# Two row stages of a decoder step as four 32-column matmuls side by side

**Profiler page.** How to read it: one execution, slowest core, us unless ns; L and a number is a source line. 1 busy time by engine, 2 the same in 40 slices (tenths; PEclk the granted TensorE clock), 3 DMA queues, 4 the chain that set the end, 5 groups by cost and what they waited for, 6 DMA issues and landing times.

```text
span 434.0 us, 7360 instructions; the slowest of 8 cores (431.6 to 434.0 us)
## 1 busy us (share of the span) xinstructions
PE 401.7 (93%) x2410; PEld 217.5 (50%) x2424; DVE 237.7 (55%) x409; ACT 181.8 (42%) x323; POOL 117.7 (27%) x157
## 2 busy tenths in 40 slices
PE   0269999999999999999999999999999999999993
PEld 0244745444555665555555555554555555444441
DVE  0252665567788896943232322323327567788885
ACT  0616746887533333333222222221212222577775
POOL 1310640266810962200322212141113232300000
PEclk9997999999999999999999999999999999999998
DMA  8999996759994240093070000069720231397344
GB/s 166 213 294 339 237 166 120 185 67 153 179 157 63 32 69 2 0 138 57 3 102 2 0 2 0 2 87 164 175 111 0 72 124 54 74 302 310 149 164 173
DMA packets 28057, 51.07 MB, mean 118 GB/s; under 512 B 1522, under 2 KB 18290, under 8 KB 28004
## 3 DMA queue, kind: packets, MB, share of 16 engines
q0 software_dynamic: 17744, 18.88, 31.6%
q1 hardware_dynamic: 10132, 31.46, 22.4%
q10 hardware_dynamic: 144, 0.26, 0.2%
HBM read 60.65 MB, written 9.28 MB: 161 GB/s over the span
## 4 chain that ended last, share of the span: by engine, by line
PE 78%; DMA 6%; DVE 5%; POOL 4%; issue 4%; ACT 2%; DVEq 0%; POOLq 0%; ACTq 0%
PE pbk L365 39%; PE pbk L544 11%; PE pbk L516 6%; PE pbk L521 6%; DMA w_scale<-w_ada 6%; PE pbk L463 5%; PE pbk L441 4%; DVE psw L713 2%; PE pbk L528 1%; PE pbk L536 1%; DVE apool L722 1%; PE pbk L503 1%; PE pbk L452 1%; PE pbk L399 1%; POOL psumT L994 1%
## 5 line engine op out<-in xcount | busy, mean ns | idle before, releaser
L1021 POOL TENSOR_TENSOR mergedT<-sma,smb 128x412 bf16<-128x412 bf16 (+1 forms) x40 | 41.9, 1049 | 141.8 <-DVE smb L883 141.8
L880 DVE TENSOR_TENSOR sma<-pbk,sma 128x412 bf16<-128x412 f32 (+1 forms) x40 | 23.5, 588 | 98.3 <-PE pbk L516 97.4
L365 PE MATMUL pbk<-hT,w_ma 128*128 128x412 bf16 (+1 forms) x320 | 62.4, 338 | 0.0
L365 PE MATMUL pbk<-hT,w_mb 128*128 128x412 bf16 (+1 forms) x320 | 62.4, 337 | 0.0
L645 ACT ACTIVATE sma<-pbk 128x412 bf16<-128x412 f32 (+1 forms) x40 | 20.6, 515 | 95.7 <-PE pbk L365 95.5
L544 PE MATMUL pbk<-w_out,mergedT 128*128 128x512 bf16 x250 | 54.9, 379 | 0.3
L365 PEld LDWEIGHTS pbk<-hT,w_ma 128*128 128x128 bf16 x320 | 31.0, 98 | 25.2 <-issue 0.9
L365 PEld LDWEIGHTS pbk<-hT,w_mb 128*128 128x128 bf16 x320 | 31.2, 97 | 24.7
L544 PEld LDWEIGHTS pbk<-w_out,mergedT 128*128 128x128 bf16 x256 | 25.0, 98 | 30.1
L441 PE MATMUL pbk<-hT,w_a 128*128 128x512 bf16 (+1 forms) x156 | 31.8, 356 | 3.1 <-DVE w_a L761 1.6
L516 PE MATMUL pbk<-sga,w_bab 128*128 128x412 bf16 (+1 forms) x160 | 34.5, 337 | 0.0
(11 more groups left out here) (155 smaller groups left out, 539.5 us busy)
## 6 DMA issues: line engine op xcount, KB each, us to landing
xin<-xp SPq DMA_DIRECT2D x8, 512.0 KB, 16.1
xhi<-xp SPq DMA_DIRECT2D x8, 512.0 KB, 17.8
w_f<-w_out SPq DMA_DIRECT2D x2, 2048.0 KB, 11.3
xlo<-xp SPq DMA_DIRECT2D x8, 512.0 KB, 9.7
yp<-xhi SPq DMA_DIRECT2D x8, 512.0 KB, 5.8
yp<-xlo SPq DMA_DIRECT2D x7, 512.0 KB, 2.6
w_scale<-w_ada POOLq DMA_DIRECT2D x2, 1024.0 KB, 21.9
wa_f<-w_in SPq DMA_DIRECT2D x2, 1024.0 KB, 25.5
```

What stands on the lines that cost most here:

```text
L365: ins = e.matmul(bk[:, 0:c1 - c0], w[:, k, j * 128:(j + 1) * 128], hT[:, k, c0:c1], start=k == 0, stop=k == 7)
L880: e.tensor_tensor(sma[n % 3][:, 0:w], bk[:, 0:w], sma[n % 3][:, 0:w], ALU.mult).then_inc(s("t1"), up("t1", (i, p)))
L1021: e.tensor_tensor(mergedT[:, i, c0:c1], sma[n][:, 0:c1 - c0], smb[n][:, 0:c1 - c0], ALU.add).then_inc(s("merged"), up("merged", (i, p)))
```

**Timings so far.**

| | before |
|---|---|
| timed runs, median | 435.65 us |
| profiled execution, span of the slowest core (core 0) | 434.0 us |
| profiled execution, spans of the 8 cores | 431.6 to 434.0 us |
| PE busy | 401.7 us, 93% of the span |
| DVE busy | 237.7 us, 55% |
| ACT busy | 181.8 us, 42% |
| POOL busy | 117.7 us, 27% |

**Reference program.**

```python
def layer(x, c, prefix, pos0, w_ada, b_ada, norm_gain, w_in, ..., w_branch_a, w_branch_b, w_out):
    mod = jax.nn.silu(c) @ w_ada + b_ada
    shift, scale, gate = jnp.split(mod, 3, axis=-1)
    h = rmsnorm(x, norm_gain) * (1.0 + scale[:, None]) + shift[:, None]
    z = h @ w_in
    ...
    merged = jax.nn.sigmoid(ma) * (ya @ w_branch_a) + jax.nn.sigmoid(mb) * (yb @ w_branch_b)
    x = x + gate[:, None] * (merged @ w_out)
```

**Change tried.** Both stages keep their 16 matmuls of 512 columns. Before, the eight of one column half followed each other into rows 0 to 16 of one bank. Now the row blocks are split into even and odd, and with the two column halves that makes four accumulations, each into 32 rows of its own: half 0 into rows 0 and 32 of one bank, half 1 into rows 64 and 96 of another. A matmul's output rows are the columns of the array that it uses, so the four use four separate strips of 32 columns. Four matmuls, one for each strip, stand next to each other in the program, and that is done four times. The even and odd sums are added on DVE: for the gate rows by a second addition, for the output rows by a copy and an addition into a new tile `out_s`, with the product by the gate after them. PE takes both banks and waits for both weight halves before the first matmul.

```diff
+    out_s = sb("out_s", [NS, D], F32, O_CONST + 768)
...
             elif stage == "gate" and at_[0] == "rows":
-                for hh in range(2):
-                    bk = bank(("gate", hh), "gate_s", hh)
-                    wait_weights(f"gate{hh}")
-                    for k in range(8):
-                        ins = e.matmul(bk[0:NC_GATE, :], cT[:, k, :], slot_of[f"gate{hh}"][:, k, :], start=k == 0, stop=k == 7)
-                    ins.then_inc(s("bank"), up("bank", ("gate", hh)))
+                bks = [bank(("gate", hh), "gate_s", hh) for hh in range(2)]
+                wait_weights("gate0")
+                wait_weights("gate1")
+                for i in range(4):
+                    for hh in range(2):
+                        for odd in range(2):
+                            at0 = 64 * hh + 32 * odd
+                            ins = e.matmul(bks[hh][at0:at0 + NC_GATE, :], cT[:, 2 * i + odd, :], slot_of[f"gate{hh}"][:, 2 * i + odd, :],
+                                           start=i == 0, stop=i == 3)
+                        if i == 3:
+                            ins.then_inc(s("bank"), up("bank", ("gate", hh)))
             elif stage == "out" and at_[0] == "rows":
-                for hh in range(2):
-                    bk = bank(("out", SAMPLE, hh), "gated", hh)
-                    wait_weights(f"out{hh}")
-                    pe.wait_ge(s("merged"), at("merged", (7, 0)))
-                    for k in range(8):
-                        ins = e.matmul(bk[0:NS, :], mergedT[:, k, 0:NS], slot_of[f"out{hh}"][:, k, :], start=k == 0, stop=k == 7)
-                    ins.then_inc(s("bank"), up("bank", ("out", SAMPLE, hh)))
+                bks = [bank(("out", SAMPLE, hh), "out_s", hh) for hh in range(2)]
+                wait_weights("out0")
+                wait_weights("out1")
+                pe.wait_ge(s("merged"), at("merged", (7, 0)))
+                for i in range(4):
...
             elif stage == "gate" and at_[0] == "rows":
...
-                    e.tensor_tensor(gate_s[:, half], bk[0:NC_GATE, :], bg[:, half], ALU.add).then_inc(s("gate_s"), up("gate_s", hh))
+                    even, odd = (bk[64 * hh + 32 * q:64 * hh + 32 * q + NC_GATE, :] for q in range(2))
+                    e.tensor_tensor(gate_s[:, half], even, bg[:, half], ALU.add).then_inc(s("gate_mid"), up("gate_mid", hh))
+                    dve.wait_ge(s("gate_mid"), at("gate_mid", hh))
+                    e.tensor_tensor(gate_s[:, half], odd, gate_s[:, half], ALU.add).then_inc(s("gate_s"), up("gate_s", hh))
...
-                    dve.wait_ge(s("gate_s"), at("gate_s", 1))
-                    e.tensor_tensor(gate_s[0:NS, half], bk[0:NS, :], gate_s[0:NS, half], ALU.mult).then_inc(s("gated"), up("gated", hh))
+                    even, odd = (bk[64 * hh + 32 * q:64 * hh + 32 * q + NS, :] for q in range(2))
+                    e.tensor_copy(out_s[:, half], even).then_inc(s("out_even"), up("out_even", hh))
+                    dve.wait_ge(s("out_even"), at("out_even", hh))
+                    e.tensor_tensor(out_s[:, half], odd, out_s[:, half], ALU.add).then_inc(s("out_s"), up("out_s", hh))
+                dve.wait_ge(s("gate_s"), at("gate_s", 1))
+                for hh in range(2):
+                    half = slice(hh * 512, (hh + 1) * 512)
+                    dve.wait_ge(s("out_s"), at("out_s", hh))
+                    e.tensor_tensor(gate_s[0:NS, half], out_s[:, half], gate_s[0:NS, half], ALU.mult).then_inc(s("gated"), up("gated", hh))
```

More of the change, by code:

```diff
@@ new lines, in pe_program @@
+                wait_weights("gate0")
[8 more added lines that the diff above has]
+                            ins.then_inc(s("bank"), up("bank", ("gate", hh)))
+            elif stage == "out" and at_[0] == "rows":
+                bks = [bank(("out", SAMPLE, hh), "out_s", hh) for hh in range(2)]
[4 more added lines that the diff above has]
+                    for hh in range(2):
+                        for odd in range(2):
+                            at0 = 64 * hh + 32 * odd
+                            ins = e.matmul(bks[hh][at0:at0 + NS, :], mergedT[:, 2 * i + odd, 0:NS], slot_of[f"out{hh}"][:, 2 * i + odd, :],
+                                           start=i == 0, stop=i == 3)
+                        if i == 3:
+                            ins.then_inc(s("bank"), up("bank", ("out", SAMPLE, hh)))
```

**After the run.** Change in run time: -1.2%.

The changed kernel takes 430.23 us (median, 429.63 to 430.69) against 435.51 us (435.01 to 436.04) for the kernel before in the same comparison: ratio 0.988, 95% interval 0.9866 to 0.9894, 5.28 us less. The prediction was 430.6 us, with 429.8 to 433.4 as its range. The profiled span of the slowest core went from 434.0 to 428.1 us, 5.9 us less.

A forecast was written before the change was run, and what follows sets the result against it. PE was taken to bound the kernel at both row stages. Each stage's 3.46 us becomes 0.94, 2.52 less; the sum 5.04, taken as 5.0, off 435.65 gives 430.6 us, range 429.8 to 433.4.

The forecast's parts named there:

- What bounds the kernel: Both row stages: PE is busy throughout, so a microsecond taken from either place comes off the end.
- The streams: Both row stages: four strips stream at once, a group taking 0.216 us like one matmul; full overlap had chance 0.74.
- The step between strips: Inside a group of four: 0.025 us a step, taken from L419, so the last strip ends 0.075 us later.
- Two signs among those of the prediction: Profile after: each stage spans about 1.3 us instead of 3.62; the first out matmul comes 5 us earlier.
- Entry and exit: Where narrow matmuls meet 128-column ones around each stage: 0.10 us each, paid before already and unchanged.
- The additions on DVE: Gate and out stages: 0.79 us each; gate row ready as before, next merge's product 1.0 to 1.5 late, costing nothing.
- The cover: Behind the out rows: DVE's 3.0 us idle and banks asked for some 6.7 us later hide the late product.
- Waits that move: PE's wait for both weight halves has over 3 us left; the w_out reload has 2.3 us left; no cost.
- No overlap: Rival for both stages: matmuls still follow each other at 0.216 us, 435.65 us; chance 0.07.
- serial steps: Slower rival, 15 steps of each stage: drains or weight loads add 3.0 or 4.9 us, 438.7 or 440.6; chance 0.06.
- Half overlap: Rival for both stages: feed limited to L419's rate, 431.6 us, or only two streams at once, 432.2; chance 0.11.
- given back behind DVE: Rival: the w_out reload lands too late and part of the 5.0 us is lost, 431 to 435; chance 0.02.

The follow-up runs named there:

- e6: Changed kernel with only the gate rows side by side, output rows as in the kernel before: 433.58 us, ratio 0.994.
- e7: Changed kernel plus a small 128-column matmul between the groups of four, three a stage, results unused: 431.33 us, ratio 0.9901.
- e4: Changed kernel plus six dependent 16x512 products on DVE behind the output rows' products, results unused: 430.48 us, ratio 0.9882.
- e5: Changed kernel plus sixteen dependent 16x512 products on DVE behind the output rows' products, results unused: 439.34 us, ratio 1.0084.
- e3: Changed kernel with one strip for each column half over all eight row blocks, so no partial sums on DVE: 433.37 us, ratio 0.9928.
- e9: Changed kernel with each strip taking 256 output columns over all eight row blocks, 32 matmuls a stage, no partial sums: 431.54 us, ratio 0.9891.
- e1: Changed kernel with the four matmuls of one strip emitted behind each other, then the next strip's: 431.2 us, ratio 0.9889.
- e8: Changed kernel with the samples' rows of v also on four strips, partial sums added on DVE: 434.58 us, ratio 0.9974.
- e10: Changed kernel with the samples' rows of v also on four strips of 128 output columns, four Gelus, no sums: 433.74 us, ratio 0.9937.

**Why the prediction was right, point by point, and where it was not.**

*What bounds the kernel.* Right. A microsecond of PE in these two places came off the end: 5.16 us in the trace, 5.28 in the medians, and e6 shows each stage paying separately.

*The streams.* Right: the four strips stream at once. A group of four lasts 0.216 us, from group start to group start (0, 222, 438 and 654 ns in the gate stage), as one matmul did.

*The step between strips.* This term of the sum was mis-sized. I took 0.025 us from line 419; it measured 3 to 4 ns. The last strip of a group starts 0.010 us after the first, not 0.075. In a stage that is 0.065 us, 0.13 in all: the trace's 5.16 is nearer to the 5.2 that the prediction gave for free steps than to its 5.04. Why the pairs of L419 stand further apart no run looked for. Two signs among those of the prediction do not follow from this sum. A stage from first start to last end would by its terms be 3 x 0.216 + 0.075 + 0.38 = 1.10 us and not about 1.3; it measured 1.04. And the first output matmul comes earlier by one stage's gain only, 2.52 in the sum and 2.60 in the table; the 5 us that the last sentence asks for there belong behind the second stage.

*The time.* That 430.6 and 430.23 lie so close is in part luck. The span came out at 428.1 and not 429.0, most of that in the first and the last row of the table, and the median stands 2.1 above the span where 1.65 was carried over; the two errors partly cancel.

*Entry and exit.* Right: 0.10 each, still there. The group ahead of the gate rows last starts at 296.65 and takes 0.17, the gate rows start at 296.91; the last strip gives way at 296.91 + 0.87 = 297.78 and the merge begins at 297.89. e7 shows what they are.

*The additions on DVE.* Hidden, as predicted, but shorter than I costed them. The timeline of DVE in the kernel after:

```profile
298.06 0.68 DVE L901 TENSOR_TENSOR gate_s<-pbk,bg 17x512 f32<-17x512 f32 x1 [0.31 <-PE pbk L532]
298.85 0.68 DVE L903 TENSOR_TENSOR gate_s<-pbk,gate_s 17x512 f32<-17x512 f32 x1
299.56 0.69 DVE L901 TENSOR_TENSOR gate_s<-pbk,bg 17x512 f32<-17x512 f32 x1
300.35 0.69 DVE L903 TENSOR_TENSOR gate_s<-pbk,gate_s 17x512 f32<-17x512 f32 x1
...
311.76 0.68 DVE L918 COPY out_s<-pbk 16x512 f32<-16x512 f32 x1 [0.31 <-PE pbk L545]
312.54 0.68 DVE L920 TENSOR_TENSOR out_s<-pbk,out_s 16x512 f32<-16x512 f32 x1
...
314.66 1.27 DVE L925 TENSOR_TENSOR gate_s<-out_s,gate_s 16x512 f32<-16x512 f32 x2
315.97 0.59 DVE L891 TENSOR_TENSOR sma<-pbk,sma 128x414 bf16<-128x414 f32 x1
319.63 0.59 DVE L891 TENSOR_TENSOR sma<-pbk,sma 128x412 bf16<-128x412 f32 x1 [2.57 <-PE pbk L517]
...
320.83 2.05 DVE L911 TENSOR_TENSOR w_out<-w_f,gateB 128x512 bf16<-128x512 f32 x2
```

A dependent operation does start 0.11 us after its producer's end (298.06 + 0.68 to 298.85), but the next half's, which depends on nothing just ahead of it, follows at 0.71 (298.85 to 299.56). The two products from SBUF took 1.27 together, not 0.90 each. So the gate row was ready 4.13 us after the stage began (301.04 - 296.91), where before it took 4.41. The merge's product behind the output rows, due at 311.58 + 3.86 = 315.44, ran at 315.97: it had no idle time ahead of it, as foretold, but was 0.5 late and not 1.0 to 1.5. One merge later DVE idles 2.57 us again and waits for PE. The cover was what the prediction said, a bank asked for 6.7 us later: e4 stays inside it, and e5 passes it by what PE waits. Without that cover the bare lateness may not be the whole price: after the 6.31 us wait in e5 the slower clock took another 2.15 us. For a wait of 1.0 to 1.5 us no run shows it.

*Waits that move.* Right: PE waits for neither weight half; the last wait of PE that the profile lists is the one at 133.95. For the reload of `w_out` in the kernel after, the issues (duration ns min/median/max, first and last start us), and the time to landing:

```profile
L1099 SPq DMA_DIRECT2D w_f<-w_out x2: 383/392/400, 306.0 to 335.5; - x2
...
DMA to landing us min/median/max: 9.8/10.9/12.0
```

Issued at 306.0 and landed by 318.0 at the latest; DVE asks for it at 320.83 (L911 above), with 2.8 us left where I had 2.3.

*The rivals.* No overlap and serial steps are refuted by the starts. Half overlap did not happen with four strips, and its other form, two streams at a time, is what e3 builds: its 3.4 us in the trace are the 3.4 of the prediction. The reading that L419 shows the rate at which the array can be fed is refuted with it: four streams of 512 columns in 0.216 us are 9.5 columns a ns, against the 5.8 of that row. Nothing was given back behind DVE.

The serial rival's rule had not been tested by a row for loads into another strip. Now it has: the timeline of 0.03 us at the start of the gate rows in the kernel after, PEld and PE.

```profile
296.91 0.10 PEld L532 LDWEIGHTS pbk<-w_gate,cT 128*17 128x17 bf16 x6 [0.34 <-issue]
296.91 0.40 PE L532 MATMUL pbk<-w_gate,cT 128*17 128x512 bf16 x4
```

Six weight loads and four matmuls have started before the first matmul, 0.38 us long, is a tenth through, and all use all 128 rows. (The 0.34 is idle time of the weight loads for which the profile shows no releaser.)

The Trainium skill (TensorE: Matmul & The Clock Gate, Part 3, "Packing small matmuls") says that loads overlap matmuls in flight only where the row group differs. These loads have the same row group and other column strips, and the trace does not bear the rule out; the measurement decides. The span rule of the Trainium skill in the same section, some 4 ns a tile, agrees: 3 to 4 ns here, and the estimate of 430.5 us that the prediction worked out from it stands beside 430.23 measured.

**What to carry to other kernels.**

Where matmuls use 16 or 17 stationary columns, as here, look for four independent accumulations and give each a 32-column strip of its own: the four then cost the time of one, and what is left is the change of width on the way in and out, which the narrow matmuls paid before as well. Prefer to split the output columns over the strips (e9): it needs no sums, and PE's time is the same (0.99 us against 0.98). Do it only where PE sets the end at that place; where it waits a little later anyway, as at the samples' rows of v, the saved time comes back as a longer wait, and a longer wait may bring a slower clock with it.

**What the hardware showed that I had not expected.**

The order in the program is not the order of the starts. With the strips written one after the other (e1), the eighth matmul of the program started fourteenth. The records do not name the strip, but with 0.216 us between starts inside one strip, as in the kernel before, matmul 5 of the program started at 14 ns and matmul 2 at 223. The first start of each strip fits its place in the program times 3.3 to 3.5 ns, and the last strip's first matmul, thirteenth in the program, started fourth.

The Trainium skill (TensorE: Matmul & The Clock Gate, Part 3, "Packing small matmuls") states that matmuls start and end in the order of the program. The changed kernel's trace agrees; e1's does not, for matmuls of different strips, where the semaphore of the eighth matmul stands on the fourteenth to start.

The clock can fall after a short wait, and need not. After PE had waited 2.62 and 2.70 us (e8, e10) the granted clock from 137 to 140 us was 0.50 and 0.51, and after 6.31 us (e5) it was 0.50; after 0.87 us, in the changed kernel, it stayed at 1.00. In e10 that slower stretch cost more than the stretch up to the wait had grown: 1.7 us against 0.5. All eight cores of e10 slowed behind the wait, and seven of the eight in e8. The other one, core 3, waited 2.60 us as well and kept its clock; its stretch behind the gating is 30.86 us, as in the changed kernel, where the seven have 32.1 to 32.6:

```profile
137.00:140.00 3.00, 3.00 (x19) 1.67 (x19) 2.65 (x5) 1.34 (x2) 0.00 (x0) 1.00 0.02 5
```

So the wait alone does not decide; what else does, no run here shows.
